# A table of slots for the weight ring, and shorter steps around the choice of experts

**Profile.** One profiled execution on the slowest core, in us unless ns is written; L12 is line 12 of the kernel. 1 busy time (PEld: TensorE's weight loads), 2 busy tenths in 40 slices (PEclk: granted clock), 3 DMA queues, 4 the chain that ended last, 5 costly groups with the idle time before them and its releaser, 6 DMA issues.

```text
span 374.1 us, 2734 instructions; the slowest of 8 cores (371.2 to 374.1 us)
## 1 busy us (share of the span) xinstructions
PE 221.3 (59%) x904; PEld 84.9 (23%) x904; DVE 222.8 (60%) x491; ACT 66.2 (18%) x128; POOL 82.1 (22%) x93
## 2 busy tenths in 40 slices
PE   2949599999997349840209432653266326543654
PEld 2314144433373134420102110111011101110111
DVE  0779758742883740952999966466574443444371
ACT  4690361344121120010020011000120000000002
POOL 3027400000000000271105513431342134317000
PEclk9978699999998958995557968676865686666668
DMA  7999989999999999999999999999999999999991
GB/s 180 315 347 341 340 295 308 330 320 344 350 338 340 341 328 354 338 298 347 337 339 345 342 350 338 342 319 327 343 338 347 341 336 347 340 342 322 333 309 59
DMA packets 17873, 121.08 MB, mean 324 GB/s; under 512 B 2114, under 2 KB 2370, under 8 KB 3908
## 3 DMA queue, kind: packets, MB, share of 16 engines
q0 software_dynamic: 9792, 67.11, 53.0%
q1 hardware_dynamic: 7776, 53.61, 43.4%
q10 hardware_dynamic: 292, 0.19, 0.2%
HBM read 120.64 MB, written 0.26 MB: 323 GB/s over the span
## 4 chain that ended last, share of the span: by engine, by line
DMA 55%; PE 13%; DVE 8%; issue 4%; POOL 3%; ACT 2%; SPq 0%; POOLq 0%; DVEq 0%
DMA ring<-uv,row_idx 27%; DMA ring<-stream 21%; PE psum L1088 7%; DMA ring<-uv,half_idx 6%; PE psum L851 3%; DVE ring L781 3%; DVE ring L567 2%; POOL ring L377 2%; PE psum L917 1%; PE psum L963 1%; POOL ring L388 1%; PE psum L923 1%; DVE conv_u L793 1%; ACT rows L449 0%; ACT probs L449 0%
## 5 line engine op out<-in xcount | busy, mean ns | idle before, releaser
L1088 PE MATMUL psum<-ring,conv_u 128*64 128x512 f32 x256 | 87.7, 846 | 98.9 <-DVE conv_u L793 98.7
L781 DVE CUSTOM_DVE_ANT_0 ring<-ring,psum 128x1024 f32<-128x1024 f32 x64 | 77.1, 1220 | 63.7 <-DMA ring<-uv,row_idx 61.7
L377 POOL DMA_INDIRECT ring<-uv,row_idx x60 | 57.4, 957 | 228.3 <-DVE row_idx L760 113.6
L567 DVE CUSTOM_DVE_ANT_0 ring<-ring,silu_c 128x1024 f32<-128x1024 f32 x44 | 54.1, 1269 | 21.9 <-DMA ring<-stream 21.9
L1088 PEld LDWEIGHTS psum<-ring,conv_u 128*64 128x64 f32 x256 | 23.6, 194 | 162.6 <-DVE conv_u L793 113.0
L547 ACT ACTIVATE gelu<-dots 128x4 f32<-128x4 f32 x16 | 3.3, 205 | 158.2 <-DVE dots L781 158.2
L917 PE MATMUL psum<-hT,probs 128*128 128x512 f16 x64 | 18.5, 441 | 9.6 <-ACT probs L449 5.2
L358 POOL TENSOR_TENSOR hT<-hT,rstd 128x512 f32<-128x512 f32 x8 | 13.8, 1756 | 23.4 <-PE psum L897 15.3
L1038 PE MATMUL psum<-ring,own 128*64 128x256 f32 (+1 forms) x96 | 16.6, 493 | 1.4 <-ACT own L520 0.7
L871 PE MATMUL psum<-ident,mod 128*64 128x128 f32 x64 | 6.1, 351 | 16.9 <-DVE mod L582 15.8
L923 PE MATMUL psum<-rows,hT 128*128 128x512 f16 x64 | 15.2, 380 | 0.0
(11 more groups left out here) (153 smaller groups left out, 257.1 us busy)
## 6 DMA issues: line engine op xcount, KB each, us to landing
ring<-stream SPq DMA_DIRECT2D x48, 1024.0 KB, 26.5
hT<-xT SPq DMA_DIRECT2D x4, 512.0 KB, 8.6
keys_sb<-keys SPq DMA_DIRECT2D x1, 1024.0 KB, 22.4
ring<-uv,row_idx POOLq DMA_INDIRECT x60, 25.1
ring<-uv,half_idx POOLq DMA_INDIRECT x8, 23.5
out<-tmp SPq DMA_DIRECT2D x1, 128.0 KB, 1.8
out<-tmp ACTq DMA_DIRECT2D x1, 128.0 KB, 1.8
par_sb<-par ACTq DMA_DIRECT2D x1, 48.5 KB, 6.1
```

What stands on the lines that cost most here:

```text
L377: pool.indirect_dma_start(out=block(n), out_offset=None, in_=uv, in_offset=bass.IndirectOffsetOnAxis(ap=row_idx[:, g, k:k + 1], axis=0)).t ...
L567: dve.tensor_tensor_reduce(out=w[:, D * j:D * j + D], in0=w[:, D * j:D * j + D], in1=silu, scale=1.0, scalar=0.0, op0=ALU.mult, op1=ALU.ad ...
L781: dve.tensor_tensor_reduce(out=w, in0=w, in1=bank(TWIN_BANK, 2), scale=1.0, scalar=0.0, op0=ALU.mult, op1=ALU.add, accum_out=dots[:, n // ...
L1088: ins = pe.matmul(bank(V_BANK)[OWN * a:OWN * a + OWN, :], w_diag[:, n // BATCH % 2, n % BATCH, :], w[:, BANK * a:BANK * a + BANK], start=( ...
```

**Starting point.**

| | us |
|---|---|
| median of 3 runs | 378.09 (377.26 to 379.06) |
| the profiled execution | 375.87 |
| its span (slowest core, core 1) | 374.1 |
| spans of all cores | 371.2 to 374.1 |
| PE / VectorE / ScalarE / GpSimd busy | 221.3 / 222.8 / 66.2 / 82.1 |
| bytes moved by the core's DMA engines | 121.08 MB, mean 324 GB/s |

**Task.**

```python
mod = silu(c) @ ada_w + ada_b                       # 6 pieces of 1024: sh1, sc1, g1, sh2, sc2, g2
h = rms_norm(x, gain) * (1 + sc1) + sh1
gb, gc, hx, q, k, v = split(h @ w_in)               # 6 pieces of 512
y_conv = gb * causal_depthwise_conv(gc * hx, conv_w)        # 3 taps
y_attn = attention(q, k, v)                         # 8 heads of 64, causal over the 512 tokens here
y = group_rms_norm(concat([y_conv, y_attn])) @ w_out        # groups of 64
x = x + g1 * rms_norm(y, gain)
h = rms_norm(x, gain) * (1 + sc2) + sh2
s1, i1 = top_k(first half scores, 16); s2, i2 = top_k(second half scores, 16)   # 8 heads, 128 keys a half
top_s, pos = top_k(all 256 sums s1 + s2, 16); e = i1 * 128 + i2 at pos          # 16 of 16384 experts
w = softmax(top_s) * gelu(h . u[e])
x = x + g2 * rms_norm(sum of w * v[e], gain)
```

**Change tried.**

- A table `RELEASED` says in which order slots come free. Piece n takes the slot of piece `RELEASED[n - 12]`; the gathered blocks take slots in the order of the last 12 uses.
- The modulation pieces SC2 and SH2 move up in the stream: SC2 behind the first half of gc, SH2 ahead of the output weights. VectorE does SC2 ahead of the softmax, and SH2 around the convolution products.
- The rows of the convolution (partitions 0 to 63) and of attention (64 to 127) are normed apart, each with its own sums and root; attention's squares are taken by ScalarE from PSUM.
- The first output projection half goes ahead of the second transposes. The row of SH2 is read from PSUM, not copied.
- The first eight experts of a head group are chosen from the 64 sums of the first eight keys of each half, before the second eight keys are known; the second eight from all 256 sums.
- The twin products (h2 repeated for both halves) go behind the first scores.

```diff
-          + [("gc", 0), ("gc", 1), ("hx", 0), ("hx", 1)] + [("ada", SC2 + 2 * j) for j in range(4)]
-          + [("wout", j) for j in (0, 2, 1, 3)] + [("ada", SH2 + 2 * j) for j in range(4)]
+          + [("gc", 0)] + [("ada", SC2 + 2 * j) for j in range(4)] + [("gc", 1), ("hx", 0), ("hx", 1)]
+          + [("ada", SH2 + 2 * j) for j in range(4)] + [("wout", j) for j in (0, 2, 1, 3)]
...
+RELEASED = [0, 1, 4, 5, 6, 7, 2, 3, 10, 11, 16, 17, 18, 19, 8, 21, 9, 22, 23, 12, 13, 24, 14, 15, 20, 28, 25, 29, 30,
+            26, 27, 31] + list(range(32, len(STREAM)))
+SLOT_OF, TURN_OF = list(range(RING)), [1] * RING
+for n in range(RING, len(STREAM)):
+    SLOT_OF.append(SLOT_OF[RELEASED[n - RING]])
+    TURN_OF.append(TURN_OF[RELEASED[n - RING]] + 1)
+LAST_USE = RELEASED[len(STREAM) - RING:]
...
         def block(n):
-            return ring[:, n % RING, :]
+            return ring[:, SLOT_OF[LAST_USE[n % RING]], :]
...
                 if n >= RING:
-                    if STREAM[n - RING][0] == "ada":
-                        sp.wait_ge(s_ada, int(ADA_SEEN[n - RING]))
+                    last = RELEASED[n - RING]
+                    if STREAM[last][0] == "ada":
+                        sp.wait_ge(s_ada, int(ADA_SEEN[last]))
                     else:
-                        sp.wait_ge(s_wused, int(W_SEEN[n - RING]))
-                sp.dma_start(ring[:, n % RING, :], stream[n]).then_inc(s_slot[n % RING], 16)
+                        sp.wait_ge(s_wused, int(W_SEEN[last]))
+                sp.dma_start(ring[:, SLOT_OF[n], :], stream[n]).then_inc(s_slot[SLOT_OF[n]], 16)
...
             gate_of(GT1, PG1P).then_inc(s_mod, 1)
+            for j in range(4):
+                ada_slot(SC2 + 2 * j)
+            ch.link(add_bias(SC2))
+            scale_of(SC2, PG2).then_inc(s_mod, 1)
             for hp in range(PAIRS):
                 dve.wait_ge(s_score, hp + 1)
...
+            ch.link(dve.tensor_tensor(y_sq[convs, :], y[convs, :], y[convs, :], ALU.mult))
+            group_sums(convs)
+            dve.wait_ge(s_grstd, 1)
+            group_scaled(convs, y[convs, :])
             dve.wait_ge(s_ya, 1)
...
+            group_sums(heads)
             transposed(0)
+            dve.wait_ge(s_grstd, 2)
+            group_scaled(heads, bank(PV_BANK)[heads, :])
             transposed(1)
...
-                part = slice(8 * r, 8 * r + 8)
-                top8([(best_v[:, g, :], best_p[:, :], cand, cand2)], r)
+                part, width, here, bits = (slice(0, 8), 8, cand8, 3) if r == 0 else (slice(8, K16), K16, cand, 4)
+                top8([(best_v[:, g, :], best_p[:, :], here, cand2)], r)
...
                 key_round(g, 0)
+                add_first_scores()
+                expert_round(g, 0)
                 key_round(g, 1)
                 add_scores()
-                expert_round(g, 0)
                 expert_round(g, 1)
...
             spread_row(0, GT1)
-            spread_row(1, SC2)
             pe.wait_ge(s_y, 1)
             transpose_heads(0)
+            mix(0)
+            pe.wait_ge(s_y, 2)
             transpose_heads(1)
-            mix(0)
+            spread_row(1, SC2)
             mix(1)
...
             expert_queries(0)
+            transpose_queries(0)
+            expert_scores(0)
             twin_rows(0)
-            transpose_queries(0)
             twin_rows(1)
-            expert_scores(0)
```

More of the change, by code:

```diff
@@ L176, in build @@
         cand, cand2 = conv_w[:, 0, 0:256], conv_w[:, 0, 256:512]
-        hot = conv_w[:, 1, 0:256].rearrange("p (h k a) -> p h k a", h=2, a=K16)
+        hot, cand8 = conv_w[:, 1, 0:256], conv_w[:, 1, 256:320]
         best_v = sb("best_v", [P, PG, K16])
@@ L275, in landed @@
             n = SLOT_AT[(kind, j)]
-            eng.wait_ge(s_slot[n % RING], 16 * (n // RING + 1))
-            return ring[:, n % RING, :]
+            eng.wait_ge(s_slot[SLOT_OF[n]], 16 * TURN_OF[n])
+            return ring[:, SLOT_OF[n], :]
         def low_part(w):
@@ L366, in _ @@
                 if n < RING:
-                    last = len(STREAM) - RING + n
+                    last = LAST_USE[n]
                     if STREAM[last][0] == "ada":
@@ L401, in log_exp_tables, with inverse_root @@
                     act_func_set_id=LOG_EXP_TABLES))
-            def inverse_root(dst, src, width):
-                ch.link(act.activation(dst, src, ACT.Ln, bias=eps_sb[0:dst.shape[0], :], scale=1.0 / width))
+            def inverse_root(dst, src, width, part=slice(0, P)):
+                ch.link(act.activation(dst, src, ACT.Ln, bias=eps_sb[part, :], scale=1.0 / width))
                 return act.activation(dst, dst, ACT.Exp, scale=-0.5)
@@ L491, in _ @@
                 act.activation(probsT[:, hp, :], bank(PROB_BANK[hp]), ACT.Copy).then_inc(s_pT, 1)
+            act.wait_ge(s_gss, 1)
+            inverse_root(gsum[0:OWN, :], gsum[0:OWN, :], HD, slice(0, OWN)).then_inc(s_grstd, 1)
             act.wait_ge(s_pv, 1)
-            act.activation(y[OWN:P, :], bank(PV_BANK)[OWN:P, :], ACT.Copy).then_inc(s_ya, 1)
-            act.wait_ge(s_gss, 1)
-            inverse_root(gsum[:, :], gsum[:, :], HD).then_inc(s_grstd, 1)
+            act.activation(y_sq[OWN:P, :], bank(PV_BANK)[OWN:P, :], ACT.Square).then_inc(s_ya, 1)
+            act.wait_ge(s_gss, 2)
+            inverse_root(gsum[OWN:P, :], gsum[OWN:P, :], HD, slice(OWN, P)).then_inc(s_grstd, 1)
             def modulation_row(r):
@@ L515, in _ @@
             token_norm(1, x_sb[:, :], SUM_BANK)
-            modulation_row(2)
             act.wait_ge(s_h2tr, 1)
@@ L646, in _ @@
             for j in range(3):
-                ada_slot(SC2 + 2 * j)
+                ada_slot(SH2 + 2 * j)
             dve.wait_ge(s_taps, 3)
@@ L659, in _ @@
                                   ).then_inc(s_u, 1)
-            ada_slot(SC2 + 6)
-            ch.link(add_bias(SC2))
-            scale_of(SC2, PG2).then_inc(s_mod, 1)
+            ada_slot(SH2 + 6)
+            add_bias(SH2).then_inc(s_mod, 1)
             def transposed(a):
@@ L675, in _, with group_sums, group_scaled @@
             ch.link(dve.tensor_tensor(y[0:OWN, :], bank(CONV_BANK)[0:OWN, :], gbq_sb[0:OWN, :], ALU.mult))
-            dve.wait_ge(s_ya, 1)
[L678 to L684, removed]
+            def group_sums(part):
+                dve.tensor_reduce(gsum[part, :], y_sq[part, :].rearrange("p (g d) -> p g d", d=HD), AX.X, ALU.add
+                                  ).then_inc(s_gss, 1)
+            def group_scaled(part, src):
+                dve.tensor_tensor(y[part, :].rearrange("p (g d) -> p g d", d=HD),
+                                  src.rearrange("p (g d) -> p g d", d=HD),
+                                  gsum[part, :].unsqueeze(2).to_broadcast([OWN, GROUPS // 2, HD]), ALU.mult
+                                  ).then_inc(s_y, 1)
+            convs, heads = slice(0, OWN), slice(OWN, P)
+            ch.link(dve.tensor_tensor(y_sq[convs, :], y[convs, :], y[convs, :], ALU.mult))
+            group_sums(convs)
+            dve.wait_ge(s_grstd, 1)
+            group_scaled(convs, y[convs, :])
+            dve.wait_ge(s_ya, 1)
+            group_sums(heads)
             transposed(0)
+            dve.wait_ge(s_grstd, 2)
+            group_scaled(heads, bank(PV_BANK)[heads, :])
             transposed(1)
-            for j in range(3):
-                ada_slot(SH2 + 2 * j)
             dve.wait_ge(s_rowev, 1)
@@ L699, in _ @@
                                      op0=ALU.mult, op1=ALU.add).then_inc(s_x1, 1)
-            ada_slot(SH2 + 6)
-            add_bias(SH2).then_inc(s_mod, 1)
             dve.wait_ge(s_rowev, 2)
@@ L708, in _ @@
             dve.wait_ge(s_nrstd, 2)
-            dve.wait_ge(s_rowev, 3)
-            dve.scalar_tensor_tensor(out=h2[:, :], in0=tmp[:, :], scalar=norm[:, 1:2], in1=rows[:, 2, :],
+            dve.wait_ge(s_row, 3)
+            dve.scalar_tensor_tensor(out=h2[:, :], in0=tmp[:, :], scalar=norm[:, 1:2], in1=bank(ROW_BANK[2]),
                                      op0=ALU.mult, op1=ALU.add).then_inc(s_h2, 1)
@@ L737, in key_round, with add_first_scores @@
                       for p in range(2)], r)
+            def add_first_scores():
+                dve.tensor_copy(top_f[:, :, 0:8], top_i[:, :, 0:8])
+                ch.link(dve.tensor_tensor(cand8.rearrange("p (a b) -> p a b", a=8),
+                                          top_v[:, 0, 0:8].unsqueeze(2).to_broadcast([P, 8, 8]),
+                                          top_v[:, 1, 0:8].unsqueeze(1).to_broadcast([P, 8, 8]), ALU.add))
             def add_scores():
-                dve.tensor_copy(top_f[:, :, :], top_i[:, :, :])
+                dve.tensor_copy(top_f[:, :, 8:K16], top_i[:, :, 8:K16])
                 ch.link(dve.tensor_tensor(cand.rearrange("p (a b) -> p a b", a=K16),
@@ L745, in expert_round @@
             def expert_round(g, r):
-                part = slice(8 * r, 8 * r + 8)
-                top8([(best_v[:, g, :], best_p[:, :], cand, cand2)], r)
```

(35 more changed lines are left out.)

**Outcome.** The edit saved 0.83% of the run time.

The changed kernel takes 373.83 us (median of 11 runs, 373.07 to 375.31), and the kernel before, run beside it, 377.26 us (11 runs, 375.28 to 379.06). The ratio is 0.9917 with a 95% interval of 0.9894 to 0.9940: the change takes 0.6 to 1.1% off, 3.1 us at the middle of the interval.

A forecast was written before the change was run, and what follows sets the result against it. The prediction took the transfer of weights and expert rows as the bound: 378.1 - 2.3 (gap) - 0.2 (other parts) = 375.6 us, 8 times in 10 between 373.0 and 378.2 us.

The forecast's parts named there:

- The sum: Whole kernel: 378.1 us less 2.3 for the gap and 0.2 for the other parts gives 375.6 us.
- What bounds the kernel is the transfer.: Nearly the whole run: weights and expert rows stream at some 338 GB/s; engine savings count only in gaps or the tail.
- The size of the gap: Transfers from 52 to 68 us: 193 GB/s lacking for 4 us, so 2.3 us to win.
- There is one gap.: Transfers before the tail: only 52 to 68 us runs thin, the issuing queue waiting up to 26.0 us for key matmuls.
- The other parts act while the transfers are full: 0 to 0.5 us together.: Expert indices, split norms, first expert round, twin products: VectorE and TensorE ready sooner, then wait for bytes; 0 to 0.5 us.
- The output weights now come four pieces later: Weight stream: moving modulation pieces ahead delays the output weights by four slots, which the query weights behind should hide.
- The way to the other side: Last modulation slots: earlier gathers take bandwidth, transfers run dry 3 to 4 us, 379.5 us; slower by over 0.5%: 0.09.

The follow-up runs named there:

- a kernel with the long table: Changed kernel with the choice of experts and the twin products put back, table, stream order and norms kept: 377.87 us, ratio 0.9934 (0.9902 to 0.9965).

**Why the prediction was right, and where it was too small.**

**The main cause.** The kernel is bound by its transfers, and the change won because the weight pieces no longer run dry between 48 and 84 us. The queue that issues them used to wait 26.0 us for the key matmuls to free one slot of the ring, while slots of modulation pieces further on were free; the table lets the free slots go first. With a slot table alone, nothing else of the change, the kernel took 0.9966 of the time before (0.9938 to 0.9994), and with the whole change 0.9962 (0.9941 to 0.9982) on the same chip. With the slot table put back alone, everything else of the change in place, it was 0.9990 (0.9963 to 1.0018) on another.

**The sum.** 375.6 us were forecast and 373.8 measured. Of the 1.8 us between them 0.8 are the starting point: 378.1 us was the median of three runs, and eleven gave 377.3. The rest is the gain, 2.5 us forecast and 3.4 measured. On another chip the same change won only 1.4 us (0.7 to 2.2), so its size is not one number, and the closeness of the forecast is in part luck.

**"What bounds the kernel is the transfer."** Right. From 84 to 360 us each of the eight cores moved 337 to 338 GB/s before and after the change, and the lead in bytes that stood at 30 MB was still there at 120 MB.

**The size of the gap: 2.3 us forecast, 2.6 us measured.** The term was worked out from four stretches of core 1 between 52 and 68 us. Over the eight cores the stretch from 48 to 68 us moved 301.4 GB/s on the mean before (292 to 323) and 345.5 after (343 to 347), which at 338 GB/s is (345.5 - 301.4) x 20 / 338, or 2.6 us.

**"There is one gap."** This step was wrong. The stretch from 68 to 84 us was thin too, 332 GB/s on the mean before against 342 after: 10 x 16 / 340, or 0.5 us. The hint stood in the same row of the profile as the 26.0 us: the queue waited twice for the key matmuls, 41.9 us together, so the second wait, for the slots behind the second halves of k and v, was 15.9 us. With only the first wait taken away, by handing on the slots of pieces 14 to 19 in another order, the queue met the second one 18.5 us long, and the stretch from 68 to 84 us fell to 288 to 332 GB/s. The kernel won 1.3 us at the middle of an interval from 0 to 2.6; its bytes, level at 20 MB with those of a kernel with the long table on the same chip, were 1.6 us behind them at 40 MB. One wait hid behind the other. 2.6 and 0.5 us, less 0.4 us of slightly slower transfers behind 84 us (337.1 for 337.6 GB/s over 276 us), make the 2.7 us of lead at 120 MB. The medians differ by 3.4 us and the ratio stands for 3.1 (2.3 to 4.0); the part above 2.7 us is within the interval.

**"The other parts act while the transfers are full: 0 to 0.5 us together."** Right, as far as the runs resolve it: on one chip the kernel with a slot table alone and the kernel with the whole change were 0.04% apart, give or take 0.3%. But they do not make the engines ready sooner all along, as was forecast. The chain from the first scores to the first indices did become shorter. These rows of VectorE on core 1, first before and then after the change, show its first maximum and its first indices:

```profile
149.29 0.50 DVE L729 MAX8 top_v<-psum 128x8 f32<-128x128 f32 x2 [11.61 <-PE psum L1060]
...
155.18 0.17 DVE L760 SCALAR_TENSOR_TENSOR row_idx<-sel 128x8 uint32<-128x8 f32 x1
```

```profile
148.84 0.50 DVE L748 MAX8 top_v<-psum 128x8 f32<-128x128 f32 x2 [9.67 <-PE psum L1091]
...
152.15 0.17 DVE L788 SCALAR_TENSOR_TENSOR row_idx<-sel 128x8 uint32<-128x8 f32 x1
```

That is 3.3 us in place of 5.9. But over the eight cores the chain began later, at 149.8 us on the mean, after 148.1 before, so that the first gather was issued only 1.0 us sooner (153.5 for 154.5). On that one chip the table alone brought the first maximum 0.4 us sooner than before (148.4 for 148.8 us) and the whole change brought it 2.3 us later (151.1): the other parts together cost 2.7 us ahead of the scores. The output weights now come four pieces later, which the prediction thought hidden; that they are the reason was not tried alone. None of it shows at the end: with the choice of experts and the twin products put back, the first gather came at 159.6 us, and the kernel still won 0.66% (0.35 to 0.98%).

**The way to the other side**, a dry spell where the first gathered blocks must be used up before new ones can be issued, did not come as forecast. A trace of it is there: on two of the eight cores one stretch of 2 us at 194 us fell to 217 and 242 GB/s, which is (338 - 217) x 2 / 338 = 0.7 us and 0.6 us. On the first of them no gather had been issued between 178.1 and 195.3 us. The kernel before has such waits too, and single thin stretches stand elsewhere in both kernels (258 GB/s at 176 us after the change and at 250 us before, on one core each).

**What to carry to other kernels.**

Where the transfers set the time, count bytes over time and look for the stretches in which the rate falls, for these are what can be won. Engine work that became shorter beside a full queue won nothing here that the runs resolve. A ring that is filled in order is held up by its slowest slot, so hand slots on in the order in which they come free. And when a wait is taken away, look at the next one of the same kind in the same row, because it can hide behind the first and give much of the lead back.

**What was not expected of the hardware.**

**From chip to chip the time differs by about as much as the effect.** The kernel before took 377.26 us on the chip of the result and 380.1 us on the two others, 2.8 us more, where the change won 3.1 and 1.4 us. The bytes from 40 to 120 MB took 237.1 us on the first and 239.7 us on the last, so most of the difference is the rate of the transfers. The spell cost less on the last chip: 20 MB were through at 65.4 us on both, though 16 MB were through at 51.3 us on the first and 51.9 us on the last, and from 48 to 68 us its cores moved 310 GB/s on the mean, against 301 on the first. A likely reason, which no run tests, is that slower pieces leave more of them still on the way when the queue waits.

**A lower clock on two cores went with later slots.** In the run with the table put back, cores 6 and 7 were granted clocks of 0.81 to 0.85 in the stretches that the key and value matmuls fill, where the others had 0.98 to 1.00. On core 6 the clock was 1.00, its upper level of 2.4 GHz, from 46 to 52 us, and 0.81, between that and the lower level of 1.2 GHz, in every 2 us from 54 to 84 us; TensorE ran matmuls without a pause before it fell and after. Core 6:

```profile
48.00:68.00 20.00, 19.95 (x81) 8.09 (x80) 13.71 (x22) 9.73 (x15) 0.00 (x0) 0.85 0.98 323
68.00:84.00 16.00, 16.00 (x63) 6.25 (x63) 10.18 (x19) 4.67 (x10) 0.00 (x0) 0.81 0.81 256
```

It ran 63 matmuls between 68 and 84 us where core 0 ran 74, and its transfers fell to 256 GB/s, where core 0 had 321. The queue's two waits for the key matmuls came to 44.7 and 45.1 us on these two cores, and to 41.2 to 42.6 us on the six others. That fits slots which come free later because the matmuls run slower; it is not shown, since the clock wasn't set and this is one execution, the longest of the twelve.

**The end of core 7.** The last four blocks are fetched as halves, the u halves first and the v halves behind. On core 0 of the changed kernel the last v half landed at 363.6 us, and 4 matmuls were left. On core 7 the last u half landed only at 362.6 us, and its dot product and 16 matmuls were still to come. First core 0, then core 7 (start, us, what of the chain that ended last):

```profile
339.20 24.37 DMA ring<-uv,half_idx
363.62 1.10 PE psum L1119 x4
```

```profile
336.33 26.23 DMA ring<-uv,half_idx
362.58 1.22 DVE ring L809
364.76 6.60 PE psum L1119 x16
```

The halves landed in the order in which they were issued, on core 7 too: its last v half was issued at 341.15 us and took 26.2 to 26.4 us, so it landed at about 367.4 us, 3.8 us after that of core 0. The windows show both ends, first core 0 and then core 7:

```profile
362.00:364.00 2.00, 1.70 (x8) 0.40 (x8) 0.00 (x0) 0.00 (x0) 0.00 (x0) 1.00 0.14 55
364.00:366.00 2.00, 1.08 (x6) 0.30 (x2) 0.47 (x1) 0.79 (x3) 0.00 (x0) 1.00 0.00 0
```

```profile
362.00:364.00 2.00, 0.00 (x0) 0.00 (x0) 1.23 (x2) 0.16 (x1) 0.00 (x0) 0.96 0.38 156
364.00:366.00 2.00, 1.24 (x4) 0.53 (x6) 0.59 (x2) 1.33 (x2) 0.00 (x0) 0.50 0.07 27
366.00:368.00 2.00, 2.00 (x6) 0.47 (x4) 0.00 (x0) 0.00 (x0) 0.00 (x0) 0.50 0.04 14
```

From 364 to 368 us core 7 still moved 27 and 14 GB/s with a DMA share of 0.07 and 0.04, about what one of the sixteen engines alone would show. Its 16 matmuls took 6.60 us, at a granted clock of 0.50, the lower level of 1.2 GHz, up to 370 us, behind 2 us without a matmul; the last 4 of core 0 took 1.10 us at 1.00. So core 7 ended at 376.2 us and core 0 at 369.6. The same kind of end, a dot product and 16 matmuls behind the last u half, is in the profile of the kernel before on that last chip (on three cores). Why the last halves take longer on some cores, the traces don't tell.
